# Convolution weights held in the free half of the gate region and loaded earlier, in an eight-core hybrid decoder trunk

## The edit

All six blocks 2 to 7 are loaded by one transfer into the second half of `GT` (from byte 12,800), asked for at the start of attention, right behind blocks 0 and 1; the reloads of `wd` are gone. The second half of u is stored to the scratch as two transfers (blocks 4 and 5, then 6 and 7), and each copy of u waits for the store of its own blocks alone; the first half is still one transfer. The tail rows of u move to `RS`, those of k and v to `TMP`. The arithmetic, silu too, is the same.

```diff
         def ub_stage(G, hf):
-            ut = gtf[:, 3200:3200 + 768].rearrange("p (k c) -> p k c", c=96)
+            ut = RS[:, 0:768].rearrange("p (k c) -> p k c", c=96)
...
-                        glu(ut[:, ch, :], G.T - 96, G.T, "tail")
+                        glu(ut[:, ch, :], G.T - 96, G.T, f"RS{ch // 4}")
                     yield
-            hs = slice(hf * 4, hf * 4 + 4)
-            dmas("sp", [(uscr[G.g, hs, :, 0:G.UW].rearrange("k p c -> p k c"), G.uT[:, hs, :])],
-                 reads=[f"uT{c}" for c in range(hf * 4, hf * 4 + 4)], writes=[f"us{hf}"], sem=f"d_us{hf}")
...
+                if m == 3 or m == 1 and hf:
+                    h0, hs = (ch - 1, slice(ch - 1, ch + 1)) if hf else (0, slice(0, 4))
+                    dmas("sp", [(uscr[G.g, hs, :, 0:G.UW].rearrange("k p c -> p k c"), G.uT[:, hs, :])],
+                         reads=[f"uT{c}" for c in range(h0, ch + 1)], writes=[f"us{c}" for c in range(h0, ch + 1)], sem=f"d_us{ch}")
+                    if G.SA:
+                        dmas("sp", [(sscr[hs].rearrange("k p c -> p k c"), G.ub[:, hs, :, :].rearrange("p k r b -> p k (r b)"))],
...
         def kv_stage(G):
-            kst = gtf[:, 3968:3968 + 384].rearrange("p (a c) -> p a c", c=192)
-            vst = gtf[:, 4352:4608]
-            vst2 = gtf[:, 4608:4864]
+            kst = tf[:, 1040:1424].rearrange("p (a c) -> p a c", c=192)
+            vst = tf[:, 1424:1680]
+            vst2 = tf[:, 1680:1936]
             if G.SA:
-                place("GATES", [("tail", 12800, 19456)])
+                place("TMP", [("tail", 4160, 7744)])
...
         def conv_stage(G):
             load_wd(0, "wd0")
             load_wd(1, "wd1")
+            place("GATES", [("wdm", 12800, 25088)])
+            wm = gtb[:, 6400:12544].rearrange("p (k a b) -> p k a b", k=6, a=32)
+            dmas("sp", [(wm, wdb[2:8].rearrange("k p a b -> p k a b"))], reads=["wdb"], writes=["wdm"], sem="d_wdm")
             yield
...
-                dmas("sp", pairs, reads=[f"us{ch // 4}"] + ([f"ss{ch // 4}"] if G.SA else []), writes=[f"X{i}"], sem=f"d_X{i}")
+                dmas("sp", pairs, reads=[f"us{ch}"] + ([f"ss{ch}"] if G.SA else []), writes=[f"X{i}"], sem=f"d_X{i}")
...
-            place("AT", [("wdm", 0, 8192)])
-            wm = AT[:, 0:4096].rearrange("p (k a b) -> p k a b", k=4, a=32)
-            dmas("sp", [(wm, wdb[2:6].rearrange("k p a b -> p k a b"))], reads=["wdb"], writes=["wdm"], sem="d_wdm")
...
-                wk, wv = (f"wd{ch % 2}", wd[ch % 2][:, :, :]) if ch < 2 or ch > 5 else ("wdm", wm[:, ch - 2, :, :])
+                wk, wv = (f"wd{ch}", wd[ch][:, :, :]) if ch < 2 else ("wdm", wm[:, ch - 2, :, :])
...
-                if ch < 2:
-                    load_wd(ch + 6, wk)
```

More of the change, by code:

```diff
@@ L492, in ub_stage @@
                         glu(G.ub[:, ch, 31:35, :].rearrange("p r b -> p (r b)"), t0, G.T, f"ub{ch}")
-                        glu(ut[:, ch, :], G.T - 96, G.T, "tail")
+                        glu(ut[:, ch, :], G.T - 96, G.T, f"RS{ch // 4}")
                     yield
-            hs = slice(hf * 4, hf * 4 + 4)
-            dmas("sp", [(uscr[G.g, hs, :, 0:G.UW].rearrange("k p c -> p k c"), G.uT[:, hs, :])],
-                 reads=[f"uT{c}" for c in range(hf * 4, hf * 4 + 4)], writes=[f"us{hf}"], sem=f"d_us{hf}")
-            if G.SA:
-                dmas("sp", [(sscr[hs].rearrange("k p c -> p k c"), G.ub[:, hs, :, :].rearrange("p k r b -> p k (r b)"))],
-                     reads=["ubs"] + [f"ub{c}" for c in range(hf * 4, hf * 4 + 4)], writes=[f"ss{hf}"], sem=f"d_ss{hf}")
+                if m == 3 or m == 1 and hf:
[4 more added lines that the diff above has]
+                        dmas("sp", [(sscr[hs].rearrange("k p c -> p k c"), G.ub[:, hs, :, :].rearrange("p k r b -> p k (r b)"))],
+                             reads=["ubs"] + [f"ub{c}" for c in range(h0, ch + 1)], writes=[f"ss{c}" for c in range(h0, ch + 1)],
+                             sem=f"d_ss{ch}")
             if hf == 1:
                 if G.SA:
-                    dmas("sp", [(u_o[:, :, :], ut)], reads=["tail"], sem="d_o2")
+                    dmas("sp", [(u_o[:, :, :], ut)], reads=["RS0", "RS1"], sem="d_o2")
                 if not G.last:
```

## The computation

```python
def _project(h, w_in, b_gate):
    p = h @ w_in
    q, k, v, u, gl = jnp.split(p, [...], axis=-1)
    ua, ub = jnp.split(u, 2, axis=-1)
    u = ua * jax.nn.sigmoid(ub)                                   # GLU, (..., D_CONV)
    gates = jax.nn.sigmoid(gl + b_gate).reshape(*lead, N_BRANCH, D_MODEL)
    return q, k, v, u, gates

def _conv_tail(ubuf, conv_w, conv_b, cln_g, cln_b, w_conv_o):
    c = lax.conv_general_dilated(ubuf, conv_w[:, None, :], (1,), 'VALID', ..., feature_group_count=D_CONV) + conv_b
    c = jax.nn.silu(_layernorm(c, cln_g, cln_b))
    return c @ w_conv_o

def _finish(x, y_att, y_conv, gates, w_attn_o, w_out, norm2_g, w_up, w_down):
    ya = y_att @ w_attn_o
    mix = (gates[..., 0, :] * ya + gates[..., 1, :] * y_conv) @ w_out
    h = x + mix
    z = _rmsnorm(h, norm2_g) @ w_up
    return h + jnp.square(jax.nn.relu(z)) @ w_down
```

## Baseline

| what | value |
|---|---|
| time, median of 3 runs | 3547.96 us (3545.12 to 3552.78) |
| profiled execution: its time, its span | 3547.48 us, 3545.8 us (cores 3528.3 to 3545.8) |
| TensorE busy | 3406.3 us, 96% of the span |
| VectorE, ScalarE, GpSimd busy | 30%, 23%, 13% |
| chain that ended last | TensorE 87%, DMA 4%, of it `AT<-wdb` 2% |
| granted TensorE clock, mean of the span, 8 cores | 0.983 to 0.987 |

### Its profile

The page is one execution under the profiler, slowest core; times in us unless marked ns, Lnnn a source line. Parts: engine busy times, 40 slices in busy tenths (PEclk is TensorE's granted clock), DMA queues, the critical chain, the costliest instruction groups (busy, mean ns, idle before and its releaser), DMA issues.

```text
span 3545.8 us, 62090 instructions; the slowest of 8 cores (3528.3 to 3545.8 us)
## 1 busy us (share of the span) xinstructions
PE 3406.3 (96%) x24208; PEld 2202.0 (62%) x24208; DVE 1052.7 (30%) x1963; ACT 825.6 (23%) x1877; POOL 478.2 (13%) x604
## 2 busy tenths in 40 slices
PE   7979999999999989999999999998889999999997
PEld 5546777777776545666666666664556666666664
DVE  2423222222234434132222222345341222222223
ACT  2443132111101444113210111113431132110103
POOL 0112020011012113003001110121130030000003
PEclk9989999999999999999999999999989999999998
DMA  8775786677778375567666666687776575565553
GB/s 173 121 145 104 138 164 125 127 144 149 141 160 188 79 144 104 111 111 146 115 114 129 131 123 112 135 163 126 139 143 130 113 157 120 121 128 105 110 118 91
DMA packets 83262, 460.61 MB, mean 130 GB/s; under 512 B 7552, under 2 KB 39936, under 8 KB 61568
## 3 DMA queue, kind: packets, MB, share of 16 engines
q0 software_dynamic: 27520, 351.48, 55.8%
q1 hardware_dynamic: 55456, 105.17, 10.7%
HBM read 784.43 MB, written 31.49 MB: 230 GB/s over the span
## 4 chain that ended last, share of the span: by engine, by line
PE 87%; DMA 4%; DVE 3%; ACT 3%; issue 2%; POOL 1%; SPq 0%; ACTq 0%; DVEq 0%; POOLq 0%
PE ps L130 87%; DMA AT<-wdb 2%; ACT AT L130 1%; DVE R L130 1%; DMA yT<-R 1%; DVE TMP L130 1%; DMA MIX<-xm 1%; POOL R L130 1%; ACT TMP L130 1%; ACT R L130 0%; DVE sm L130 0%; SPq L130 0%; DVE AT L130 0%; ACT ring L130 0%; ACT GT L130 0%
## 5 line engine op out<-in xcount | busy, mean ns | idle before, releaser
L130 PE MATMUL ps<-N,w 128*128 128x384 bf16 (+3 forms) x11712 | 1798.3, 315 | 0.0
L130 PEld LDWEIGHTS ps<-N,w 128*128 128x128 bf16 x11712 | 1144.4, 98 | 644.4 <-issue 39.1
L130 PE MATMUL ps<-MIX,w 128*128 128x320 bf16 (+2 forms) x4608 | 688.8, 313 | 0.0
L130 PEld LDWEIGHTS ps<-MIX,w 128*128 128x128 bf16 x4608 | 450.9, 98 | 236.5
L130 PE MATMUL ps<-GT,w 128*128 128x320 bf16 (+2 forms) x3072 | 459.4, 313 | 0.0
L130 DVE SCALAR_TENSOR_TENSOR ring<-ps,TMP 128x320 f32<-128x320 f32 (+2 forms) x384 | 200.7, 524 | 678.6 <-PE ps L130 675.4
L130 DVE TENSOR_TENSOR R<-ps,R 128x320 f32<-128x320 f32 (+2 forms) x384 | 201.4, 524 | 672.0 <-PE ps L130 672.0
L130 PEld LDWEIGHTS ps<-GT,w 128*128 128x128 bf16 x3072 | 300.6, 98 | 157.9 <-issue 0.2
L130 POOL TENSOR_TENSOR TMP<-TMP 128x320 f32<-128x320 f32 (+2 forms) x222 | 209.3, 946 | 434.7 <-ACT TMP L130 434.7
L130 PE MATMUL ps<-R,w 128*128 128x320 bf16 (+2 forms) x1536 | 232.0, 312 | 3.2 <-ACT R L130 3.2
L130 DVE SCALAR_TENSOR_TENSOR GT<-GT,ps 128x320 f32<-128x320 f32 (+2 forms) x192 | 99.5, 520 | 398.6 <-PE ps L130 387.4
(11 more groups left out here) (104 smaller groups left out, 1409.0 us busy)
## 6 DMA issues: line engine op xcount, KB each, us to landing
w<-w_up POOLq DMA_DIRECT2D x48, 2048.0 KB, 16.9
w<-w_dn POOLq DMA_DIRECT2D x48, 2048.0 KB, 16.3
w<-w_in POOLq DMA_DIRECT2D x45, 2048.0 KB, 15.8
w<-w_ac POOLq DMA_DIRECT2D x12, 2048.0 KB, 17.1
w<-w_out POOLq DMA_DIRECT2D x12, 2048.0 KB, 16.2
AT<-xm SPq DMA_DIRECT2D x32, 384.0 KB, 11.6
AT<-xm SPq DMA_DIRECT2D x32, 352.0 KB, 9.3
MIX<-uscr SPq DMA_DIRECT2D x52, 167.0 KB, 6.3
```

Source lines behind the costliest of these rows:

```text
L130: ins = getattr(engobj, fn[0])(*fn[1], **fn[2])
```

## Timing with the edit

The edit saved 0.94% of the run time.

The changed kernel takes 3515.2 us (median of 4 runs, 3513.70 to 3517.26), the one before 3549.04 us beside it: a ratio of 0.9906, 95% interval 0.989 to 0.9922, so 33.8 us less.

What follows compares the result with a forecast made beforehand. TensorE was taken to bound the kernel, standing still for weights once in each group. 3548 - 34.9 (waits) - 5 (speed afterwards) + 4 (new waits in the last group) gave about 3512 us, range 3501 to 3529.

Steps and rivals of the forecast that it cites:

- The three waits go: Before the third convolution block of each group, TensorE's wait for late-requested weights should vanish: 34.9 us in all.
- attention's hold on the old region: Before each group's third convolution block: weights may be asked for only when attention has left AT; part of the 34.9 us.
- The idle time also costs speed afterwards: Convolution blocks behind each wait run slower; some 2 us for each group, counted as 5 us in all.
- the 1.76 us of its rows: First block behind the wait: 4.55 us for 60 recorded matmuls, against 2.79 us for 64 at full clock.
- groups 1 and 2 should just hold: Copy of block 4 can go out at about 1308 us, needed some 20 us later; groups 1 and 2 just hold.
- Some 4 us of new waits in the last group: Last group's convolution, three buffers: 6.5 us of unexplained issue waits read as late copies; some 4 us of new waits.
- The strongest way to the other side: Copies bind every block, 10 us or more a group, early blocks delay a slab in attention: about 3550 us.

## Afterwards

### Why the prediction was right

The prediction said 3512 us, within 3501 to 3529, and the kernel takes 3515.2 us. **The main cause of the measured 33.8 us is that TensorE no longer stops before the third convolution block of each group for weights that were asked for too late** (a core handles its tokens in three groups, one after the other): that wait was 34.9 us on the slowest core before (28.7 to 38.3 on the eight), and it is gone on all of them. With the request alone put back to its old place the changed kernel took 3548.9 us.

- *The three waits go, 34.9 us.* Right. Idle time of TensorE in the three convolution stretches of core 7 fell from 41.5 to 11.3 us. What counted was the request's moment: with the weights in the new region but asked for where they were before, the kernel took 3548.9 us, a ratio of 1.0004, and waited 40.2 us for them on its slowest core. The prediction named attention's hold on the old region as what kept the request late. That was not the last thing to hold it: in the kernel before, attention had left the region 1.4 to 4.0 us before the request went out, which then stood behind the last store of u in its queue, 0.64 us behind it in the second group. The hold matters all the same, since a request moved forward into the old region would still have had to wait for it; from these rows it could have gone out 1.4, 1.9 and 3.7 us earlier on core 7 at most, an estimate that no run tested. The change moved both the place and the request, so the forecast did not depend on which of them was last.
- *The idle time also costs speed afterwards, some 2 us for each group.* Right in kind, a little small: the same matmuls took 124.1 us instead of 130.5 in these stretches, 6.4 us where 5 were counted (the 1.76 us of its rows, three times, are 5.3). Where TensorE had waited 9.6 to 13.0 us, the granted clock stood on average between its two levels, 1.2 and 2.4 GHz, at 0.82 to 0.91 of the higher over the stretches; without the wait it was 1.00 in two groups and 0.94 in the last.
- *The copy of block 4 (the shifted copy of u that this block reads) can go out when block 0 is done, and groups 1 and 2 should just hold.* Right but for a wait of 0.9 us on core 7 in the first group (at most 1.8 us on any core), and it was the split of the store that made it so. With one store for the second half, all else as changed, the copies went out 17.8 us behind it, TensorE waited 9.1 us for them on the slowest core, and the kernel took 3524.4 us. The split by itself, with the weights late, was worth 0 to 8.5 us (ratio 0.9988, 0.9976 to 1.0): while TensorE stood still for the weights, a late copy cost little.
- *Some 4 us of new waits in the last group, since its unexplained issue waits were late copies.* The size was right, the reading was not. On core 7 that group has a new wait of 4.6 us for a copy of the sample tokens' u. But the issue waits (stops for which the profile shows no reason) stayed: over the whole span, most of it in that group, 4.8 to 9.2 us on the eight cores before, 4.1 to 9.8 after, and 5.1 to 8.0 on four cores with the weights' load left out. They are not late copies: one falls between matmuls of one unit, and each of them, before and after, ends shortly behind a packet of the DMA queue for instructions (last section). That the size came out all the same is in part luck.
- *The strongest way to the other side: the copies bind every block, and the early load delays attention.* Neither happened. TensorE was busy in all 43.27 us of the second group's convolution; and without any load of the six blocks the time was the same (ratio 0.9903 against 0.9906).

The sum for core 7 closes: 30.2 us less idle time (34.9 and 0.7 us of waits gone, 5.5 new) and 6.4 us less busy time are 36.6 us, and its span fell by 36.5 us. The metric fell a little less, 33.8 us, since it takes the slowest core, which was another one afterwards (core 3 in the profiled execution).

### What to carry to other kernels

When an engine waits for a load, look at two things: what the load's own place in memory waits for, and what stands ahead of it in its queue. Freeing the place was worth nothing here until the request moved too, to a point over 100 us ahead of its use. Then look for the next transfer behind the wait that goes: it was largely hidden until then, and splitting the store that it depends on was worth some 9 us with the first wait gone, 0 to 8.5 us with it there. The Trainium skill, page "DMA: Bandwidth & Descriptors", section "Rules for kernel authors", advises to issue a DMA early and to wait late; the runs agree (3515.2 us asked for early, 3548.9 us late, same place and size).

### What the runs showed of the hardware that was not expected

What else is in flight decides when a transfer lands, more than its size. The stores of u in the second group: the first part and the second of the changed kernel (core 3), and the single store of the kernel with one store for the second half (core 5); how many, KB, us from issue to landing.
```profile
uscr<-R SPq DMA_DIRECT2D x1, 400.0 KB, 2.5
...
uscr<-R SPq DMA_DIRECT2D x1, 400.0 KB, 13.8
...
uscr<-R SPq DMA_DIRECT2D x1, 800.0 KB, 17.6
```
The DMA share while they were under way was 0.43, 1.01 and 0.85. Over the eight cores the first part landed after 2.5 to 4.2 us, the second after 13.8 to 19.3 (16.7 on average), and the store of twice the size, sent at the same point, after 15.2 to 18.2 (16.9). So half a store beside a weight slab does not land in half the time; splitting helped because its first part could be sent 14.8 us earlier. The weights behave alike when they are asked for late: 1 MB took 18.3 to 24.4 us (kernel before, 24 loads, 21.5 on average) and 1.5 MB 18.7 to 26.4 us (22.5), the latter beside 400 KB of u instead of 800.

In the last group TensorE stops within a unit of 16 equal matmuls (core 3 of the changed kernel; start, us, what, and the idle time before it):
```profile
2557.98 1.96 PE L130 MATMUL ps<-N,w 128*128 128x352 bf16 x12
...
2563.10 0.82 PE L130 MATMUL ps<-N,w 128*128 128x352 bf16 x4 [3.15 <-issue]
```
```profile
2550.00:2574.00 24.00, 15.56 (x285) 10.04 (x289) 1.92 (x4) 6.13 (x13) 3.90 (x4) 0.79 1.05 204
```
The 12 matmuls ahead had read the same two tiles, so no load was missing, and the DMA engines are full around it (share 1.05, second fence). The page of the profile also lists a DMA queue for instructions; in the whole execution, and from 2558 to 2563 us (packets, MB, share):
```profile
q8 instruction: 197, 3.23, 0.4%
...
q8 instruction: 1, 0.02, 1.7%
```
That one packet of 16 KB ran from 2560.15 to 2561.51 us, and TensorE went on 1.6 us later, at 2563.10. It is so for every stop of this kind: all 34 on the eight cores of the changed kernel, and all 20 of the kernel before, end 0.9 to 1.7 us behind the end of such a packet, while of the 1176 waits of TensorE that have another cause 45 do. The Trainium skill, page "Runtime: NRT & Kernel Launch", section "Instruction fetch mechanics", says that a sequencer fetches its next instructions through a DMA queue of its own, mostly hidden. By that TensorE very likely stood still for its own instructions, 4.1 to 9.8 us on each core of the changed kernel, which were not hidden. No run took this away to prove it, and whether the full DMA engines are what delays the packets is not shown.
